# Where the key norm's weight vector is applied, and which engine scales the latents, in a hybrid convolution and latent-attention layer

## The edit

The latents are no longer multiplied by g_kv. They are only scaled by the reciprocal root, now by four ScalarE copies a group in place of VectorE's four instructions. g_kv is turned into a column (k_gain) by a new unit of two transposes and one small copy, and comes in as the scale of the high copies of the qt products, in their low parts (a scalar_tensor_tensor in place of a subtraction), and as the scale of the copies of attention's output (o_lat).

```diff
@@ -140,6 +140,8 @@
                 _unit("gg", j - 5)
             if kind == "ga" and j in (1, 4, 7):
                 _unit("kvb", j // 3)
+            if (kind, j) == ("gb", 0):
+                _unit("gain", 0)
     def keys(g):
         for a in (KL, *range(KL)):
             _unit("kt", (g, a))
@@ -317,6 +319,7 @@
         ada = at("ada", 1.8125, [3 * KD])
         a_col = at("a_col", 1.90625, [KD])
         g_col = at("g_col", 1.9375, [KD])
+        k_gain = at("k_gain", 2.59375, [KL])
         scale_b = at("scale_b", 2.78125, [KD])
         x_ss = at("x_ss", 1.96875, [SB])
         r_tok = at("r_tok", 2.03125, [SB])
@@ -884,6 +887,10 @@
                 if s == 1:
                     act.wait_ge(lt_step, 5 * g + 1)
                     act.activation(kv_t[:, 1, 4 * g:4 * g + 4], kv_t[:, 0, 4 * g:4 * g + 4], ACT.Sqrt).then_inc(lt_root, 1)
+                    act.wait_ge(lt_step, 5 * g + 5)
+                    for b in range(4):
+                        x = lat[:, 4 * (g % 2) + b, 0:KV_LORA]
+                        act.activation(x, x, ACT.Copy, scale=kv_t[:, 2, 4 * g + b:4 * g + b + 1]).then_inc(lat_n, 1)
                 if s == 2:
                     four = slice(4 * (g % 2), 4 * (g % 2) + 4)
                     act.wait_ge(lat_n, 4 * g + 4)
@@ -933,6 +940,10 @@
                     act.wait_ge(p_full, n + 1)
                     dst = gate_a if kind == "ga" else gate_b
                     free(act.activation(dst[:, i, :], bank(n)[:, 0:OWN], ACT.Sigmoid), n)
+                elif kind == "gain":
+                    act.wait_ge(p_full, n + 1)
+                    free(act.activation(k_gain[:], bank(n)[:, 0:KL * P].rearrange("p (a n) -> p a n", a=KL)[:, :, 0],
+                                        ACT.Copy), n)
                 elif kind == "gg":
                     act.wait_ge(p_full, n + 1)
                     free(act.activation(gg[:, i * CH:(i + 1) * CH], bank(n), ACT.Copy), n)
@@ -974,8 +985,9 @@
                     act.wait_ge(p_full, n + 1)
                     if i == (0, 0):
                         act.wait_ge(gb_out, 16)
+                        wait_free(act, unit("gain", 0))
                     act.activation(qt_hi[:, a, :, h, :], bank(n)[:, 0:OWN].rearrange("p (b r) -> p b r", r=RUN),
-                                   ACT.Copy).then_inc(u_act, 1)
+                                   ACT.Copy, scale=k_gain[:, a:a + 1]).then_inc(u_act, 1)
                 if n - 2 >= 0 and UNITS[n - 2][0] == "kvb":
 
                     part = UNITS[n - 2][1]
@@ -1027,7 +1039,7 @@
                     for a in range(KL):
                         ins = act.activation(o_lat[:, a, :, i, :],
                                              psum[:, 4 + k % 2, a * P:(a + 1) * P].rearrange("p (h r) -> p h r", r=RUN),
-                                             ACT.Copy)
+                                             ACT.Copy, scale=k_gain[:, a:a + 1])
                     ins.then_inc(t_free[k % 2], 1)
                 elif what == "softmax" and u + 1 < len(A_UNITS):
                     exponentials(u + 1, 0, EXP_AHEAD if len(A_UNITS[u + 1]) == 1 else len(CHUNKS[u + 1]))
@@ -1178,10 +1190,6 @@
                 if s == 1:
                     dve.wait_ge(lt_root, g + 1)
                     newton(kv_t[:, 2, blocks], kv_t[:, 1, blocks], kv_t[:, 0, blocks], lt_step, 5 * g + 1)
-                    for b in range(4):
-                        x = lat[:, 4 * (g % 2) + b, 0:KV_LORA]
-                        dve.scalar_tensor_tensor(out=x, in0=x, scalar=kv_t[:, 2, 4 * g + b:4 * g + b + 1],
-                                                 in1=gkv_row[:], op0=ALU.mult, op1=ALU.mult).then_inc(lat_n, 1)
                 if s == (3 if g < SB // 4 - 2 else 2):
                     dve.wait_ge(kn_hi_r, g + 1)
                     subtract(dve, kn_lo[:, 4 * g:4 * g + 4, :], lat[:, four, 0:KV_LORA],
@@ -1356,7 +1364,9 @@
                         groups = SB // 4 - 1 + a
                         dve.wait_ge(kn_lo_r, groups)
                         dve.wait_ge(kr_step, groups)
-                    free(subtract(dve, qt_lo[:, a, :, h, :], x.rearrange("p (b r) -> p b r", r=RUN), qt_hi[:, a, :, h, :]), n)
+                    free(dve.scalar_tensor_tensor(out=qt_lo[:, a, :, h, :], in0=x.rearrange("p (b r) -> p b r", r=RUN),
+                                                  scalar=k_gain[:, a:a + 1], in1=qt_hi[:, a, :, h, :].bitcast(F32),
+                                                  op0=ALU.mult, op1=ALU.subtract), n)
 
                 if n >= 3 and UNITS[n - 3][0] == "kvb":
                     part_n = UNITS[n - 3][1]
@@ -1550,6 +1560,9 @@
                     for k in range(KQ):
                         wait_free(pe, unit("qlat", k))
                         ins = pe.matmul(o[:, 0:OWN], ones[:], q_sq[:, k, :], start=k == 0, stop=k == KQ - 1)
+                elif kind == "gain":
+                    for a in range(KL):
+                        ins = pe.transpose(o[:, a * P:(a + 1) * P], gkv_row[:, a * P:(a + 1) * P], ident[:])
                 elif kind == "gg":
                     pe.wait_ge(diag_ready, 3)
                     for k in range(4):
```

## The computation

```python
kv_n = rms_norm(kv_lat, g_kv)          # kv_lat * rsqrt(mean(kv_lat^2) + EPS) * g_kv
kv = (kv_n @ w_ukv).reshape(bsz, s_len, 8, 128 + 128)
k_nope, v = kv[..., :128], kv[..., 128:]
q = (rms_norm(q_lat, g_q) @ w_uq).reshape(bsz, s_len, 8, 128 + 64)
o = causal_mla_attention(q_nope, q_pe, k_nope, k_pe, v)
o = (o * silu(b_z)) @ w_mla_out
m = sigmoid(g_A) * y_A + sigmoid(g_B) * o      # y_A: the convolution branch
x = x + gate * rms_norm(m @ w_out, g_post)
```

## Where the time went without the edit

| | |
|---|---|
| time, median of 3 runs | 565.9 us (564.6 to 576.61) |
| profiled execution | 567.24 us, span 565.4 us (slowest core), cores 557.3 to 565.4 |
| PE busy | 493.8 us, 87% |
| DVE busy | 375.6 us, 66% |
| ACT busy | 269.7 us, 48% |
| chain that ended last | PE 61%, DVE 13%, ACT 4%, issue 4% |

### Profiler output for the unedited kernel

How to read it: one execution, slowest core, us unless ns; L and a number is a source line. 1 busy time by engine, 2 the same in 40 slices (tenths; PEclk the granted TensorE clock), 3 DMA queues, 4 the chain that set the end, 5 groups by cost and what they waited for, 6 DMA issues and landing times.

```text
span 565.4 us, 9232 instructions; the slowest of 8 cores (557.3 to 565.4 us)
## 1 busy us (share of the span) xinstructions
PE 493.8 (87%) x3542; PEld 470.1 (83%) x3542; DVE 375.6 (66%) x709; ACT 269.7 (48%) x517; POOL 69.7 (12%) x78
## 2 busy tenths in 40 slices
PE   0248778999999999999999895899999999979995
PEld 0138778999999999999998795787988889879974
DVE  2999499777789765544578878554544444487674
ACT  2154285565675634445436346534333343564452
POOL 1343993000000000000304122000000000000000
PEclk9999999999999999999999997899999999989999
DMA  8996394999779656588534344000000000324641
GB/s 251 310 301 203 92 323 147 294 322 331 259 223 328 205 180 182 184 253 283 181 111 135 107 117 156 28 0 1 1 1 1 2 1 1 148 75 150 238 134 74
DMA packets 24651, 89.54 MB, mean 158 GB/s; under 512 B 3232, under 2 KB 3360, under 8 KB 23712
## 3 DMA queue, kind: packets, MB, share of 16 engines
q1 hardware_dynamic: 24608, 88.95, 49.1%
HBM read 84.75 MB, written 4.19 MB: 157 GB/s over the span
## 4 chain that ended last, share of the span: by engine, by line
PE 61%; DVE 13%; ACT 4%; issue 4%; DVEq 0%; ACTq 0%
PE psum L1493 18%; PE psum L1494 18%; PE psum L1495 18%; PE psum L1634 3%; DVE w_lo L713 2%; ACT f_hi L841 2%; PE psum L1620 1%; PE psum L1618 1%; DVE f_lo L713 1%; DVE lat L1183 1%; DVE qt_lo L713 1%; PE psum L1564 1%; ACT w_hi L841 1%; DVE m_a L1457 1%; DVE lat L1312 1%
## 5 line engine op out<-in xcount | busy, mean ns | idle before, releaser
L1493 PE MATMUL psum<-h_lo,w_hi 128*128 128x256 f32 (+1 forms) x424 | 123.6, 292 | 18.8 <-POOL h_lo L713 13.4
L1494 PE MATMUL psum<-h_hi,w_lo 128*128 128x256 f32 (+1 forms) x424 | 122.8, 290 | 0.0
L1495 PE MATMUL psum<-h_hi,w_hi 128*128 128x256 f32 (+1 forms) x424 | 122.1, 288 | 0.0
L713 DVE TENSOR_TENSOR w_lo<-raw,w_hi 128x1024 fp32r<-128x1024 f32 (+1 forms) x67 | 82.1, 1225 | 48.0 <-ACT w_hi L841 47.5
L1493 PEld LDWEIGHTS psum<-h_lo,w_hi 128*128 128x128 f32 x424 | 81.9, 193 | 20.8 <-issue 12.1
L1494 PEld LDWEIGHTS psum<-h_hi,w_lo 128*128 128x128 f32 x424 | 81.8, 193 | 0.0
L1495 PEld LDWEIGHTS psum<-h_hi,w_hi 128*128 128x128 f32 x424 | 81.7, 193 | 0.0
L841 ACT ACTIVATE w_hi<-raw 128x1024 fp32r<-128x1024 f32 (+1 forms) x67 | 69.2, 1035 | 23.0 <-PE psum L1495 10.8
L1376 DVE TENSOR_REDUCE row_max<-psum 128x1 f32<-128x512 f32 (+3 forms) x40 | 24.5, 612 | 53.5 <-PE psum L1620 32.8
L1009 ACT ACTIVATE pt_hi<-psum 128x512 fp32r<-128x512 f32 (+3 forms) x38 | 21.0, 554 | 57.0 <-PE psum L1634 57.0
L1493 PE MATMUL psum<-kw_lo,w_hi 128*128 128x320 f32 x128 | 40.0, 312 | 4.1 <-DVE w_lo L713 4.1
(11 more groups left out here) (256 smaller groups left out, 1269.9 us busy)
## 6 DMA issues: line engine op xcount, KB each, us to landing
raw<-in_w SPq DMA_DIRECT2D x49, 512.0 KB, 5.7
raw_b<-in_w SPq DMA_DIRECT2D x18, 512.0 KB, 8.1
ada_raw<-in_wada SPq DMA_DIRECT2D x16, 512.0 KB, 9.6
raw<-in_xt SPq DMA_DIRECT2D x16, 512.0 KB, 4.2
raw<-in_xall SPq DMA_DIRECT2D x10, 512.0 KB, 7.4
raw<-in_mo SPq DMA_DIRECT2D x8, 512.0 KB, 4.3
raw<-in_wo SPq DMA_DIRECT2D x8, 512.0 KB, 3.6
raw_b<-in_xall SPq DMA_DIRECT2D x6, 512.0 KB, 5.6
```

Of the source, the lines that this page charges most:

```text
L713: return eng.tensor_tensor(out_, x, hi.bitcast(F32), ALU.subtract)
L1493: pe.matmul(out_, a[0], b[1], start=start, stop=False)
L1494: pe.matmul(out_, a[1], b[0], start=False, stop=False)
L1495: return pe.matmul(out_, a[0], b[0], start=False, stop=stop)
```

## Expected

VectorE and ScalarE were taken to set the time at the end of the latent stage, TensorE in attention. 0.3 + 0.6 + 1.3 + 0.2 gave about +2.4 us, taken as +1.6 for slack: 567.5 us, between 565.0 and 570.0.

## Timing with the edit

Run time went up by 0.88%.

The kernel became slower: the ratio to the kernel before is 1.0088, with a 95% interval of 1.0049 to 1.0127, or about 5.0 us on 565 (2.8 to 7.2). The lowest of its six times is 569.25 us, against 564.6 before. In some executions of either kernel a die runs at a lower granted clock and the time is longer: the ratio leaves these out, while the medians of all runs (581.88 and 570.69 us) and the profiled execution (590.67 us) hold them, so I read its cores 6 and 7, whose clock was 0.972.

A forecast was written before the change was run, and what follows sets the result against it.

The forecast's parts named there:

- the series at the last group: End of latent stage: VectorE saves 2.36 us of scalings, regains it waiting for ScalarE; query products start about 0.3 us later.
- the third group: Group before the last: ScalarE needs 1.45 plus about 0.8 us where VectorE's scalings took 1.67; w_lo about 0.6 us later.
- the two earlier groups are hidden behind TensorE: Latent stage, first two groups: no cost, as TensorE waited little for weights there.
- the query parts: Low query parts before the scores: sixteen instructions at 0.42 us for 0.34, 0.08 more each, 1.3 us in all.
- the scale in the output copies costs nothing, as TensorE bounds attention: Attention: scaling the output copies by the weight vector adds no time, as TensorE sets the pace.
- The 0.2 us for the two transposes: New unit turning the weight vector into a column: its two small transposes cost about 0.2 us.
- way to a time that is not slower: 7.4 us off VectorE lets splits run early; wait at 341 to 347 shrinks some 2.3 us, giving about 563.5 us.

## Looking back

### Why the prediction was right on the direction and wrong on the size

**Main cause.** The latents come in 16 blocks, four to a group, and each group is scaled once. The scalings were put ahead of ScalarE's copy (w_hi) of the next weight tile, behind a wait for the reciprocal root that VectorE works out. Root, scalings, w_hi and VectorE's low part of the tile (w_lo) then follow one another, and VectorE, which writes the next latent only behind w_lo, stands still for 2.6 to 2.8 us a group. The latent stage, from the first to the last write of a latent, went from 76.3 to 79.7 us (core 7 of both). With the scalings moved behind that one copy and nothing else changed it took 72.3 us; with them back on VectorE, and the weight vector still folded into the queries, 74.8 us and 1.0008 of the time before (0.9979 to 1.0038); with ScalarE's scalings alone, and no weight vector, 79.3 to 79.7.

**Right in kind: the series at the last group.** The forecast was that VectorE would save its scalings and get them back as a wait, and that the first query product would come 0.3 us later. It came 0.5 us later after the last latent's write (6.8 for 6.3). The sign and the chain of steps were right. The copies were sized at 0.36 us each, from the query copies without a scale operand; four took 1.70 us, or 0.43 each.

**Right in kind, too small: the third group.** For the group before the last, +0.6 us was forecast and 1.1 was measured, by the write of the latent behind its split (1.0 on core 6). There w_lo began 1.63 us after the end of the root before (330.46 to 332.09, core 6) and 2.58 after it now (332.29 to 334.87). The forecast took 1.67 and 2.25. Most of what is missing is the copies again, 1.71 us for four in place of 1.45; the rest is about 0.1 us of handing over from engine to engine.

**Wrong: "the two earlier groups are hidden behind TensorE".** This is the step that failed. The forecast put the first two groups at nothing. They cost 1.2 and 1.1 us, as much as the third, about 2.3 us of the 5.0. I had read that TensorE waited little (4.1 us) for weights, and took this for slack. But the next thing that is late is VectorE's write of the next latent, which stands right behind w_lo. ScalarE waits for that write in its turn before it copies further weights (38.9 us of such waits in all, core 7). The delay is carried to the next group and on to TensorE's wait of 6.2 us at the end of the stage, which grew to 7.4, while its waits for w_lo grew from 4.1 to 6.3 (core 7). TensorE did not set the pace: on core 6 after the change it was busy 1.4 us longer than on core 7 up to the first query product (74.3 and 72.9), and both took as long (86.5 and 86.6). The evidence is the write of the latent behind each group's split: late by 1.2, then 2.3, then 3.4 us, never caught up.

**Right in kind, too large: the query parts.** That the low parts of the query products, now scaled by the weight vector, delay the first scores was right. +1.3 us was forecast and 0.9 measured (12.0 to 12.9; 12.9 to 13.0 with the scalings on VectorE, 12.0 to 12.1 without the weight vector). Twelve low parts took 4.78 us in place of 4.06 (core 6), or 0.06 each more. The 0.08 forecast came from instructions that read other operands.

**Wrong: "the scale in the output copies costs nothing, as TensorE bounds attention".** ScalarE's copy of the attention output went from a median of 0.277 us to 0.367 with a scale column. In two places four and two such copies stand right ahead of the exponentials that TensorE waits for. The first of them before and after, core 6:

```profile
384.85 0.79 ACT L1028 ACTIVATE o_lat<-psum 128x128 f32<-128x128 f32 x4 [2.80 <-PE psum L1653]
385.49 0.71 ACT L997 ACTIVATE probs<-psum,neg_max 128x512 f32<-128x512 f32 x1
```

```profile
390.66 1.14 ACT L1040 ACTIVATE o_lat<-psum,k_gain 128x128 f32<-128x128 f32 x4 [2.62 <-PE psum L1666]
391.68 0.71 ACT L1009 ACTIVATE probs<-psum,neg_max 128x512 f32<-128x512 f32 x1
```

TensorE's wait behind the four copies grew from 1.32 to 1.69 us and that behind the two from 0.85 to 1.03, together from 2.2 to 2.7 us, here before, core 6, and then after, core 6:

```profile
PE psum L1493 <- ACT probs L997: 2.2, 2, 1.3
```

```profile
PE psum L1503 <- ACT probs L1009: 2.7, 2, 1.7
```

So attention cost about 0.5 us more. From the first scores to the value products TensorE's idle time (length less busy time) was 7.7 us on every core before and with no weight vector, 8.2 to 8.3 on every core with the weight vector and VectorE's scalings, and 8.2 to 8.3 on cores 6 and 7 after the change. The length itself scatters more: 143.3 to 146.6 us before. That scatter is TensorE's busy time, 135.6 us at a mean granted clock of 1.00 there and 137.2 to 138.9 at 0.98 or 0.99. Core 6 was at 1.00 before and 0.99 after, so its 2.5 us of difference is mostly the clock's and not the change's. Why a core gets the one or the other stays open.

**The sum.** Latent stage, way to the first query product, query stage and attention give 3.4 + 0.5 + 0.9 + 0.5 = 5.3 us, against 5.0 from the ratio (2.8 to 7.2). The forecast had 2.4 and took 1.6, as part of it might find slack; the stages show none found. The 0.2 us for the two transposes is shown by no run: they took 0.27 us each and began 0.1 us apart (core 6), well before the latents, and what they add can't be told from the spread of the starts.

**What did not happen.** The forecast's way to a time that is not slower was that the 7.4 us taken off VectorE would let its backlog run early. It did not, as VectorE's wait for w_hi grew from 11.9 to 22.9 us. It does happen in the latent stage as soon as the order allows it: with the scalings behind the weight copy the stage took 72.3 us, and the way to the first query product 4.2 to 4.3 in place of 6.3. Whether the whole kernel then beats the one before is not shown.

### What to carry to other kernels

When work goes to another in-order engine, look at what stands behind its new place in that engine's order, and at what it must wait for: a short operation that waits for the first engine, put ahead of something the first engine will want, makes the two run in series. A small total of waits at the bottleneck is not slack in the engines that feed it; follow one block's delay to the next block and see whether anything is caught up. Time an instruction by rows with the same kinds of operands, a scale by column or by constant above all.

### What was not expected of the hardware

A scale operand read from a column made each ScalarE copy about 0.09 us longer at both widths measured: 0.277 to 0.367 us at 128 columns and 0.384 to 0.475 at 256. Rows of the output copies, before and after, core 6 (least, median, greatest ns):

```profile
L1028 ACT ACTIVATE o_lat<-psum x32: 272/277/298, 377.8 to 495.9; 128x128 f32<-128x128 f32 x32
```

```profile
L1040 ACT ACTIVATE o_lat<-psum,k_gain x32: 359/367/378, 383.6 to 502.6; 128x128 f32<-128x128 f32 x32
```

The Trainium skill, "ScalarE: Activation LUTs", section "What ACT_TABLE_LOAD costs", states that each such pointer operand adds about 93 ns to an ACTIVATE. By that rule, the trace agrees (90 and 91 ns).

VectorE's scaling of 256 fp32 columns in SBUF took a median of 484 ns as scalar_tensor_tensor with the weight row and 350 as tensor_scalar, first before and then with the scalings on VectorE, core 6:

```profile
L1183 DVE SCALAR_TENSOR_TENSOR lat<-lat,kv_t,gkv_row x16: 478/484/675, 281.2 to 340.6; 128x256 f32<-128x256 f32 x16
```

```profile
L1191 DVE TENSOR_SCALAR lat<-lat,kv_t x16: 346/350/544, 280.3 to 337.7; 128x256 f32<-128x256 f32 x16
```

The Trainium skill, "VectorE: DVE Perf Modes", section "The perf-mode tier table (the rule you actually need)", puts tensor_scalar on fp32 in SBUF at 2x and tensor_tensor, which reads two tensors, at 1x: 1227 and 2293 ns for 2048 elements. An estimate from these two figures for 256 elements is an eighth of their difference, 133 ns. The instruction before was a scalar_tensor_tensor, which reads two tensors as well; the trace agrees for it, with a difference of 134 ns.
